# Two key blocks projected together over the first chunk of tokens, with their weights loaded in halves

### What is the reference?

```python
h = rmsnorm(x, w['norm1_g'])
proj = h @ w['w_in']
a_uv, pool_in, qkv, f_raw, z, xbc, dt_raw, gate_raw = jnp.split(proj, split_points, axis=-1)
q, k, v = [t.reshape(n, L, FOX_HEADS, FOX_HEAD_DIM) for t in jnp.split(qkv, 3, axis=-1)]
```

### What was edited?

The loads of the two key blocks go out in halves, both first halves ahead of `x`, both second halves between the second and third part of `x`. ScalarE and VectorE split halves in the same order. TensorE takes the two key blocks together, channel block by channel block, into two accumulators. The third block (`xbc`, 0) is also split in halves. On VectorE both key copies of the first chunk now come ahead of the added squares and the split of the fourth block. The warm-up has 16 products instead of 28.

```diff
+HALVED = [("k", 0), ("k", 1), ("xbc", 0)]
-WARM_UP = 28
+WARM_UP = 16
...
+        def load_key_half(b, half):
+            k = slice(half * HALF, (half + 1) * HALF)
+            done = (f"ld_k{b}", f"ld_w{RAW[b]}")[half]
+            sp.dma_start(raw_of(b)[:, k, :], a["wstream"][b][:, k, :]).then_inc(sem(done), 16)
+
-        load_w(0)
+        load_key_half(0, 0)
         sp.dma_start(pv[:, 0:KD], a["pv"][:, 0:KD]).then_inc(sem("ld_g1"), 16)
-        for part in range(X_PARTS[0]):
-            load_x(0, part)
-        sp.dma_start(raw_of(1)[:, 0:HALF, :], a["wstream"][1][:, 0:HALF, :]).then_inc(sem("ld_k1"), 16)
-        sp.dma_start(raw_of(1)[:, HALF:, :], a["wstream"][1][:, HALF:, :]).then_inc(sem(f"ld_w{RAW[1]}"), 16)
+        load_key_half(1, 0)
+        load_x(0, 0)
+        load_x(0, 1)
+        load_key_half(0, 1)
+        load_key_half(1, 1)
+        load_x(0, 2)
+        load_x(0, 3)
         load_w(2)
         load_w(3)
...
+        def first_keys():
+
+            lo, hi = CHUNKS[0]
+            for k in range(KD):
+                for g in range(2):
+                    job = ("k", g, 0)
+                    if k == 0:
+                        prj_open(pe, job)
+                        pe.wait_ge(sem("lo_first"), g + 1)
+                    if k == HALF:
+                        weights_split(pe, g)
+                    pe.wait_ge(sem("h_ready"), k + 1)
+                    last = mm3(prj(job)[:, 0:hi], part_of(w_hi, g)[:, k, :], part_of(w_lo, g)[:, k, :], h_hi[:, k, lo:hi],
+                               h_lo[:, k, lo:hi], k == 0, k == KD - 1)
+                    if k == KD - 1:
+                        last.then_inc(sem("pj_full"), 1)
...
-        split_hi(("k", 0))
+        half_hi(("k", 0), 0)
+        half_hi(("k", 1), 0)
         act_e.wait_ge(sem("ld_g1"), 16)
-        h_upper(0)
-        split_hi(("k", 1))
+        h_upper(0, range(0, HALF))
+        half_hi(("k", 0), 1)
+        half_hi(("k", 1), 1)
+        h_upper(0, range(HALF, KD))
         square_first(0)
-        split_hi(("xbc", 0))
+        half_hi(("xbc", 0), 0)
+        half_hi(("xbc", 0), 1)
         square_first(1)
...
-        split_lo(("k", 0))
+        half_lo(("k", 0), 0)
+        half_lo(("k", 1), 0)
         dve.wait_ge(sem("ld_g1"), 16)
-        h_lower(0)
-        split_lo(("k", 1))
+        h_lower(0, range(0, HALF))
+        half_lo(("k", 0), 1)
+        half_lo(("k", 1), 1)
+        h_lower(0, range(HALF, KD))
+        half_lo(("xbc", 0), 0)
+        half_lo(("xbc", 0), 1)
         key_chunk(0, 0)
-        split_lo(("xbc", 0))
+        key_chunk(1, 0)
         add_halves()
         split_lo(("xbc", 1))
-        key_chunk(1, 0)
         add_quarters()
```

More of the change, by code:

```diff
@@ L630, in chunk_of @@
             for k in range(KD):
-                if c == 0 and k == HALF and GROUPS[g] == ("k", 1):
+                if c == 0 and k == 0 and GROUPS[g] in HALVED:
+                    pe.wait_ge(sem("lo_first"), HALVED.index(GROUPS[g]) + 1)
+                if c == 0 and k == HALF and GROUPS[g] in HALVED:
                     weights_split(pe, g)
@@ L641, in first_blocks @@
                 for kind in FIRST:
-                    if c == 0 and kind == ("k", 1):
-                        pe.wait_ge(sem("k1_lower"), 1)
-                    elif c == 0:
+                    if c == 0 and kind[0] == "k":
+                        if kind == ("k", 0):
+                            first_keys()
+                        continue
+                    if c == 0 and kind not in HALVED:
                         weights_split(pe, GI[kind])
@@ L1081, in split_hi @@
             g = GI[kind]
[L1082 to L1087, removed]
             weights_loaded(act_e, g)
@@ L1091, in split_hi, with half_hi, h_upper @@
             sig(sc.activation(part_of(w_hi, g), raw_of(g), ACT.Copy), "hi_ready")
-        def h_upper(c):
+        def half_hi(kind, half):
+            g = GI[kind]
+            if half == 0 and kind[0] == "k":
+                act_e.wait_ge(sem(f"ld_k{kind[1]}"), 16)
+            else:
+                weights_loaded(act_e, g)
+            k = slice(half * HALF, (half + 1) * HALF)
+            sig(sc.activation(part_of(w_hi, g)[:, k], raw_of(g)[:, k], ACT.Copy), ("hi_first", "hi_ready")[half])
+        def h_upper(c, ks=range(KD)):
             x = x_chunk(c)[0]
             lo, hi = CHUNKS[c]
-            for k in range(KD):
+            for k in ks:
                 n = KD // X_PARTS[c]
@@ L1416, in split_lo, with half_lo, h_lower @@
             g = GI[kind]
[L1417 to L1423, removed]
             dve.wait_ge(sem("hi_ready"), SPLIT[kind] + 1)
             sig(v.tensor_tensor(part_of(w_lo, g), raw_of(g), part_of(w_hi, g).bitcast(F32), ALU.subtract), "lo_ready")
-        def h_lower(c):
+        def half_lo(kind, half):
+            g = GI[kind]
+            if half == 0:
+                dve.wait_ge(sem("hi_first"), HALVED.index(kind) + 1)
+            else:
+                dve.wait_ge(sem("hi_ready"), SPLIT[kind] + 1)
+            k = slice(half * HALF, (half + 1) * HALF)
+            sig(v.tensor_tensor(part_of(w_lo, g)[:, k], raw_of(g)[:, k], part_of(w_hi, g)[:, k].bitcast(F32), ALU.subtract),
+                ("lo_first", "lo_ready")[half])
+        def h_lower(c, ks=range(KD)):
             x = x_chunk(c)[0]
             lo, hi = CHUNKS[c]
-            for k in range(KD):
+            for k in ks:
                 dve.wait_ge(sem("h_hi_done"), KD * c + k + 1)
```

### Where does the old version spend its time?

How to read it: one execution, slowest core, us unless ns; L and a number is a source line. 1 busy time by engine, 2 the same in 40 slices (tenths; PEclk the granted TensorE clock), 3 DMA queues, 4 the chain that set the end, 5 groups by cost and what they waited for, 6 DMA issues and landing times.

```text
span 388.2 us, 7825 instructions; the slowest of 8 cores (387.0 to 388.2 us)
## 1 busy us (share of the span) xinstructions
PE 378.0 (97%) x3119; PEld 367.0 (95%) x3119; DVE 193.6 (50%) x470; ACT 146.4 (38%) x313; POOL 73.5 (19%) x141
## 2 busy tenths in 40 slices
PE   8899999999999999999999999999999999999992
PEld 8799999999999999987999899999999999999992
DVE  2798448785044754446774104325666666620002
ACT  3883405431289132532743152144333333321111
POOL 1016521486014560110000007210000000000001
PEclk9999999999999999999999999999999999999998
DMA  7979121023229875547575459999998999999941
GB/s 183 313 217 303 46 56 55 2 80 106 103 89 284 248 217 165 181 149 217 148 256 167 163 203 272 262 291 282 279 301 279 284 298 280 289 288 300 302 144 57
DMA packets 24915, 79.16 MB, mean 204 GB/s; under 512 B 3788, under 2 KB 5968, under 8 KB 24752
## 3 DMA queue, kind: packets, MB, share of 16 engines
q1 hardware_dynamic: 24448, 78.01, 66.0%
q0 software_dynamic: 288, 0.53, 0.5%
q10 hardware_dynamic: 144, 0.14, 0.1%
HBM read 77.43 MB, written 1.23 MB: 203 GB/s over the span
## 4 chain that ended last, share of the span: by engine, by line
PE 92%; DMA 3%; ACT 1%; DVE 1%; issue 1%; SPq 1%; POOLq 0%; ACTq 0%; DVEq 0%
PE ps_pj L615 40%; PE ps_pj L1050 10%; PE ps_pj L597 8%; PE ps_pj L599 8%; PE ps_pj L598 8%; PE ps_pj L982 4%; PE ps_aux L603 4%; PE ps_pj L970 3%; DMA w_raw<-in_wstream 3%; PE ps_y L603 2%; PE ps_aux L799 1%; PE ps_st L603 1%; PE ps_aux L888 1%; PE ps_aux L623 0%; SPq L519 0%
## 5 line engine op out<-in xcount | busy, mean ns | idle before, releaser
L615 PE MATMUL ps_pj<-h_own,w_raw 128*128 128x134 f32 (+2 forms) x672 | 83.7, 279 | 0.0
L615 PEld LDWEIGHTS ps_pj<-h_own,w_raw 128*128 128x128 f32 x672 | 79.9, 189 | 2.4 <-issue 1.8
L615 PE MATMUL ps_pj<-h,w_raw 128*128 128x134 f32 x704 | 81.0, 277 | 0.0
L615 PEld LDWEIGHTS ps_pj<-h,w_raw 128*128 128x128 f32 x704 | 80.8, 189 | 0.0
L597 PE MATMUL ps_pj<-h_hi,w_hi 128*128 128x344 f32 (+2 forms) x160 | 51.9, 324 | 1.3 <-DVE h_lo L1433 0.8
L599 PE MATMUL ps_pj<-h_hi,w_lo 128*128 128x344 f32 (+2 forms) x160 | 50.4, 315 | 0.0
L598 PE MATMUL ps_pj<-h_lo,w_hi 128*128 128x344 f32 (+2 forms) x160 | 50.3, 314 | 0.0
L1297 ACT ACTIVATE cvt<-up,pv 128x134 f32<-128x134 f32 x44 | 21.9, 499 | 51.4 <-DVE up L1829 51.4
L1050 PE MATMUL ps_pj<-acts,w_raw 128*128 128x132 f32 x352 | 39.9, 276 | 0.0
L1050 PEld LDWEIGHTS ps_pj<-acts,w_raw 128*128 128x128 f32 x352 | 39.8, 190 | 0.0
L597 PEld LDWEIGHTS ps_pj<-h_hi,w_hi 128*128 128x128 f32 x160 | 30.1, 188 | 2.7 <-DVE h_lo L1433 1.3
(11 more groups left out here) (315 smaller groups left out, 554.0 us busy)
## 6 DMA issues: line engine op xcount, KB each, us to landing
w_raw<-in_wstream SPq DMA_DIRECT2D x131, 512.0 KB, 5.4
x_in<-in_xT SPq DMA_DIRECT2D x4, 688.0 KB, 10.5
x_in<-in_xT SPq DMA_DIRECT2D x4, 344.0 KB, 8.2
w_raw<-in_w_v SPq DMA_DIRECT2D x1, 1056.0 KB, 13.2
cst<-in_cst SPq DMA_DIRECT2D x1, 540.0 KB, 10.5
x<-in_x_own SPq DMA_DIRECT2D x1, 536.0 KB, 6.2
w_raw<-in_wstream SPq DMA_DIRECT2D x2, 256.0 KB, 10.6
out_y<-h SPq DMA_DIRECT2D x1, 402.0 KB
```

The source lines that it names most:

```text
L615: last = mm(dst, raw_of(g)[:, k, :], x[:, k, :], start=k == 0, stop=k == KD - 1)
```

### How fast was the old version?

| | before |
|---|---|
| time, median of 3 runs | 389.9 us (389.85 to 389.96) |
| the profiled execution's own time | 390.08 us |
| its span on the slowest core (core 4) | 388.2 us |
| spans of the 8 cores | 387.0 to 388.2 us |
| TensorE products (PE), busy | 378.0 us, 97% |
| TensorE weight loads (PEld), busy | 367.0 us, 95% |
| VectorE (DVE), busy | 193.6 us, 50% |
| ScalarE (ACT), busy | 146.4 us, 38% |
| chain that ended last | PE 92%, DMA 3%, ACT 1%, DVE 1% |

### What did the forecast say?

TensorE, 97% busy, was taken as the bound, so only the early products counted: 0.7 us won, part lost on VectorE, 0.4 us remaining. Predicted 389.5 us, range 388.6 to 390.8.

### What happened to the run time?

The edit cost 0.56% of the run time.

The changed kernel takes 392.3 us against 390.0: a ratio of 1.0056, 95% interval 1.0045 to 1.0067. It is slower by 2.2 us. (In some executions a whole die is disturbed; they are left out of all comparisons.)

A forecast was written before the change was run, and what follows sets the result against it.

The forecast's parts named there:

- the bytes ahead of x's first parts: Kernel start: 512 KB still precede x's first parts, so the second lands at 9.55 us and products start near 9.6.
- the unlikely case: Kernel start: 32-record warm-up ends near 6.6 us, TensorE idles 3 us, 24 products run slowly; 390.7 us; slower overall 0.24.
- 0.19 us per record: Warm-up: time read for each record outside 6 to 8 us, against 0.10 us for those inside.
- The gain of the joint projection: TensorE's two key blocks: the wait for the second block goes, 0.7 us won, of which 0.4 us remain.
- the forecast path: TensorE's start: products from near 9.6 us, 24 done by 13.5, on at 15.0, key blocks end at 18.8, before 19.5.
- VectorE's longer list: VectorE before the fourth block: 1.2 us of key copies come first, so its split ends at 22.8 us against 22.6 wanted.
- nothing later waits: After the early products: no later wait, so the remaining 0.4 us gain lasts to the kernel's end.

### Why was the prediction wrong?

The prediction was 389.5 us, the time 392.3.

- **The main cause of the outcome** is that the start of the kernel became slow in two ways that add up, and that on all eight cores TensorE's clock fell in or just behind the gap that they opened. First: the halves of the key weights are read as rows of 2 KB out of every 4 KB, and with that the loads of the first microseconds go at 114 GB/s in place of 230 (2 to 6 us, mean of the cores). x's first parts are there at 9.4 to 10.9 us (6.8 to 8.5 for the first one before the change), and with the halves read from contiguous blocks alone the kernel took 390.7 us, 1.55 us less. Second: the shorter warm-up ends at 6.4 to 7.5 us, TensorE idles 3.3 to 5.8 us, and its clock falls to 0.50 on all eight cores. With 28 warm-up products put back alone the kernel took 391.0 us, 1.25 us less; with both undone it took 389.5 us.
- **The step that failed** was that the bytes ahead of x's first parts stay the same 512 KB, so that they land as before, the second at 9.55 us, and products start near 9.6. On the slowest core both parts were there only at 10.88, and the first product started at 12.29. I counted bytes, and the rate was not the same. The 256 KB halves that I had seen in the kernel before came late, behind all of x, and showed nothing of this at the start.
- **The clock was named, but as the unlikely case.** Slower had a chance of 0.24, and the strongest way to it was that TensorE idles 3 us behind the shorter warm-up and then runs the first 24 products slowly, ending at 390.7 us, 1.2 above the forecast. That happened, and the shorter warm-up cost 1.25 us, so its size was right; but the idle was up to 5.8 us because x came later too, which the case did not have. The warm-up was to end near 6.6 us, and ended at 6.4 to 7.5; the 0.19 us per record that the prediction read would have given 7.2.
- **The gain of the joint projection** was to be 0.7 us, of which 0.4 would remain. With contiguous halves and 28 warm-up products the kernel took 389.5 us, 0.6 us faster than the one before in the medians (ratio 0.9979, 0.9969 to 0.9988). The wait for the second key block did go: in the mean of the cores the first sum of squares came 15.9 us behind the first product, where it was 16.9. But the first product started 0.6 us later, so the forecast path, from an unchanged start, is not what was measured, and on the slowest core the sum came no earlier (27.24 against 27.08). The kernel before was not run with a contiguous copy, so the 0.6 us are those of the joint projection, its lists and the copy together.
- **VectorE's longer list** was to hold up the fourth block by about 0.2 us. In the kernel with contiguous halves and 28 products TensorE waited 0.17 us for the split, with the copies and the added squares ahead of it in the chain. That the number fits is in part luck: from the half split to the end of the fourth block's split the list took 4.9 us where the prediction had 4.4 (its own terms add to 4.7), and TensorE came later too. In the changed kernel itself this wait does not show, since everything ahead of it was later.
- **That nothing later waits**, so that a shift at the start lasts to the end, held in the main: on the slowest core the first sum of squares came 3.0 us later, and the span was 2.6 us longer.

What stays open: why rows of every other 2 KB are slow when eight cores start with them. The contiguous copy is also another tensor in another place, and the runs don't separate the stride from the place. Also what the small load of the gain vector between the halves has to do with it: moving it behind both took the changed kernel to 391.5 us, 0.7 us less, but the landings of x moved little against other runs with the same loads.

### What carries over to other kernels?

Before a transfer is split to bring something forward, look at what memory each half reads, and check by the landing times, not by the bytes, that what stands behind it in the queue still comes when it did. A warm-up should end when the first data are there: too short, and the clock falls in the gap; too long, and it is itself the wait (with 40 products, until 13.0 us). With eight cores the slowest one counts, so a loss that hits a core now and then is paid nearly every time: with contiguous halves and 16 warm-up products 32 of 80 cores' executions had fallen, but at least one core in each of the ten executions.

### What did the runs show of the hardware?

- How long TensorE idled did not tell by itself whether its clock fell. After 2.04 us of idling it fell on one core, after 2.53 us in the same execution it did not, and with contiguous halves and 16 warm-up products one core idled 3.60 us and kept it (15.6 us from its first product to the sum). The mean clock of one and the same core was 0.986 in some executions of the changed kernel and 0.997 in another.
- The first products of the warm-up are slow, though the column of the granted clock reads 1.00 there: in the kernel before, 13 records fill the 3 us from 1 to 4, and 20 the 2 us from 6 to 8. The Trainium skill, "TensorE: Matmul & The Clock Gate", Part 1, says that "the default state is throttled, and activity releases the throttle", and that at a kernel's start the number of slow products differs from run to run. The same 32 records ended on core 4 at 6.47, 7.06 and 7.64 us in three of the kernels with 16 warm-up products, which agrees.
- The clock can also fall shortly after work has begun again. On core 2 of the changed kernel the first product started at 11.45 at full rate; the granted clock was 1.00 from 11 to 12 us, 0.70 from 12 to 13, and 0.50 after that until past 15.
- With the two key blocks taken together a fall costs 1.3 to 2.7 us: from the first product to the first sum of squares it took 16.5 to 17.9 us with it, 15.2 without it and without waits. In the kernel before with 16 warm-up products it was 16.7 to 17.8 us on the three cores where the clock fell, without a gap, and 16.6 to 17.4 on the five others, which each waited 0.6 us and more for x or for the second block's weights; there the slow products filled part of a wait.
